# A decoder step with expert retrieval: VectorE's sum of a V row stands one dot product behind its place in the order, not four

### What is the reference?

```python
s = einsum('thpc,hpkc->thpk', q, sub_keys)          # two halves per head, 128 keys each
sv, si = top_k(s, 16)
cand = sv[:, :, 0, :, None] + sv[:, :, 1, None, :]  # 256 candidates
top_s, top_j = top_k(cand, 16)
eidx = take_along_axis(cand_idx, top_j)
gate = softmax(top_s)
u, v = u_tab[eidx], v_tab[eidx]
h = gelu(einsum('td,thkd->thk', xk, u))
coef = gate * h
out = einsum('thk,thkd->td', coef, v)               # the sum of V rows
```

### What does the change do?

One constant. It is the number of steps by which VectorE's sum of V row k of block b-1 stands behind step k of block b: that sum is placed right behind dot product (b, k + ROW_LAG). Which rows VectorE sums, and everything else, stays.

```diff
-ROW_LAG = 4
+ROW_LAG = 1
```

### What does the profiler show before the change?

The page is one execution under the profiler, slowest core; times in us unless marked ns, Lnnn a source line. Parts: engine busy times, 40 slices in busy tenths (PEclk is TensorE's granted clock), DMA queues, the critical chain, the costliest instruction groups (busy, mean ns, idle before and its releaser), DMA issues.

```text
span 3176.2 us, 25367 instructions
## 1 busy us (share of the span) xinstructions
PE 2676.5 (84%) x6793; PEld 1224.2 (39%) x6793; DVE 2292.5 (72%) x5567; ACT 814.6 (26%) x1953; POOL 2081.3 (66%) x2177
## 2 busy tenths in 40 slices
PE   8989998889968967777788897788978998778878
PEld 7754444333323323333344442333433343223322
DVE  8968678888886676787777776666667777666554
ACT  2243323222222121121122221332322222222212
POOL 2326666777766667667677776777777767776773
PEclk9999999999989999898899999999999999999999
DMA  5249999999999999999999999999999999999995
GB/s 148 70 151 395 366 380 401 390 401 401 401 355 361 371 385 376 357 367 379 366 383 406 404 409 409 409 398 401 407 410 409 407 393 410 409 409 406 408 409 192
DMA packets 392242, 1167.90 MB, mean 368 GB/s; under 512 B 35833, under 2 KB 117321, under 8 KB 392101
## 3 DMA queue, kind: packets, MB, share of 16 engines
q0 software_dynamic: 304128, 1107.43, 89.0%
q1 hardware_dynamic: 87440, 58.02, 6.2%
q10 hardware_dynamic: 533, 0.83, 0.1%
HBM read 1160.98 MB, written 5.15 MB: 367 GB/s over the span
## 4 chain that ended last, share of the span: by engine, by line
DMA 28%; PE 24%; DVE 18%; POOL 15%; issue 8%; ACT 1%; DVEq 0%; ACTq 0%; POOLq 0%
DMA ex_u_row<-in_u_tab_dram,ex_eidx 24%; PE ex_acc L1548 16%; POOL ex_v_row L1011 8%; DVE ex_u_row L1656 7%; POOL ex_u_row L1011 7%; PE ex_q L1284 3%; DMA ex_v_row<-in_v_tab_dram,ex_eidx 2%; PE ex_turn L1395 1%; PE ex_q L1335 1%; DMA ex_u_row<-in_u_tab_dram,ex_few_idx 1%; DVE m_mix L1733 1%; DVE ex_top_at L1573 1%; DVE ex_top_at L1566 1%; DVE ex_same L1567 1%; DVE ex_same L1593 1%
## 5 line engine op out<-in xcount | busy, mean ns | idle before, releaser
L1548 PE MATMUL ex_acc<-ex_v_row,ex_diag 128*128 128x512 f32 (+1 forms) x3952 | 1920.1, 629 | 458.7 <-DMA ex_v_row<-in_v_tab_dram,ex_eidx 270.4
L1656 DVE CUSTOM_DVE_ANT_0 ex_u_row<-ex_u_row,ex_xn 128x1024 f32<-128x1024 f32 x1056 | 1267.6, 1217 | 750.3 <-DMA ex_u_row<-in_u_tab_dram,ex_eidx 711.2
L1548 PEld LDWEIGHTS ex_acc<-ex_v_row,ex_diag 128*128 128x128 f32 (+1 forms) x3952 | 740.2, 197 | 1543.9 <-issue 1232.8
L1011 POOL DMA_INDIRECT ex_v_row<-in_v_tab_dram,ex_eidx x1024 | 975.5, 953 | 545.5 <-issue 245.0
L1011 POOL DMA_INDIRECT ex_u_row<-in_u_tab_dram,ex_eidx x1024 | 990.5, 967 | 382.4 <-issue 261.2
L1117 ACT ACTIVATE ex_diag<-m_ident,ex_coef 128x128 f32<-128x128 f32 x968 | 322.2, 392 | 500.1 <-DVE ex_coef L1647 260.5
L1284 PE MATMUL ex_q<-m_mix,m_wq 128*128 128x384 f32 (+3 forms) x832 | 237.5, 439 | 6.9 <-DMA m_wq<-in_w_q_dram 5.0
L1201 ACT ACTIVATE ex_hact<-ex_hdot 128x16 f32<-128x16 f32 x66 | 14.2, 216 | 798.3 <-DVE ex_hdot L1656 798.2
L1284 PEld LDWEIGHTS ex_q<-m_mix,m_wq 128*128 128x128 f32 x832 | 142.1, 192 | 105.4 <-issue 63.1
L1054 ACT ACTIVATE ex_score<-ex_s,ex_rstd 128x128 f32<-128x128 f32 (+1 forms) x144 | 42.3, 363 | 211.0 <-PE ex_s L1295 211.0
L1733 DVE SCALAR_TENSOR_TENSOR m_mix<-m_mix,m_taps 128x512 f32<-128x512 f32 x120 | 90.3, 753 | 0.5
(11 more groups left out here) (333 smaller groups left out, 1942.9 us busy)
## 6 DMA issues: line engine op xcount, KB each, us to landing
m_wq<-in_w_q_dram SPq DMA_DIRECT2D x36, 512.0 KB, 8.9
ex_u_row<-in_u_tab_dram,ex_eidx POOLq DMA_INDIRECT x1024, 9.5
ex_v_row<-in_v_tab_dram,ex_eidx POOLq DMA_INDIRECT x1024, 9.5
fr_w<-in_w_in_dram SPq DMA_DIRECT2D x12, 512.0 KB, 4.1
m_wq<-in_w_in_dram SPq DMA_DIRECT2D x12, 512.0 KB, 15.4
m_wq<-in_w_out_dram SPq DMA_DIRECT2D x8, 512.0 KB, 15.3
m_mix<-in_w_ple_gate_dram SPq DMA_DIRECT2D x8, 512.0 KB, 14.1
out_y_prompt_dram<-m_wq SPq DMA_DIRECT2D x7, 512.0 KB, 6.7
```

The source lines that it names most:

```text
L1011: pool.indirect_dma_start(out=row[:, :], out_offset=None, in_=table, in_offset=bass.IndirectOffsetOnAxis(ap=picks(b)[:, k:k + 1], axis=0)) ...
L1548: last = nc.tensor.matmul(acc[0:rows(t), half, :], diag[:, tensor_sums(n) % DIAGS, 0:rows(t)], v_row[n % V_RING][:, half * HALF_D:(half + ...
L1656: nc.vector.tensor_tensor_reduce(out=u_row[n % U_RING][:, :], in0=u_row[n % U_RING][:, :], in1=xn[:, :], scale=1.0, scalar=0.0, op0=ALU.mu ...
```

### What were the times without the change?

| | before |
|---|---|
| median of 3 runs | 3177.04 us (3172.73 to 3177.28) |
| the profiled execution's own time | 3177.97 us |
| span of its profile | 3176.2 us |
| PE (TensorE) busy | 2676.5 us, 84% |
| DVE (VectorE) busy | 2292.5 us, 72% |
| POOL (GpSimd) busy | 2081.3 us, 66% |
| ACT (ScalarE) busy | 814.6 us, 26% |
| DMA traffic | 1167.90 MB, mean 368 GB/s |
| V rows summed by VectorE into the residual (L1673) | 56, 71.8 us busy, mean 1281 ns, from 912.2 us to 1632.4 us |

### What happened to the run time?

The edit saved 1.5% of the run time.

| | before | after |
|---|---|---|
| median | 3175.34 us (3170.91 to 3177.28, 8 runs) | 3127.13 us (3125.30 to 3130.18, 7 runs) |
| the profiled execution's own time | 3177.97 us | 3131.89 us |
| span of its profile | 3176.2 us | 3130.1 us |
| PE busy | 2676.5 us | 2665.2 us |
| DVE busy | 2292.5 us | 2291.1 us |

The ratio is 0.9851, 95% interval 0.984 to 0.9862: 48 us less. VectorE's busy time and the bytes are the same and TensorE's fell by 11 us only, so the gain is time in which things waited.

What follows compares the result with a forecast made beforehand. The prediction took the DMA rate as the next limit once V slots free sooner. From gains of 69 us (DMA rate) or 57 us (waits), less about a third, it took 43 us: 3177 - 43 = 3134 us, range 3108 to 3163 us.

Steps and rivals of the forecast that it cites:

- It frees slots, and that is the gain: VectorE's sums of V rows, 912 to 1634 us: no work goes away, slots of 56 sums free three dot products sooner.
- A sum ahead of the ranking takes the long wait away: In a burst where a gather waited 6.11 us, row 1 is summed before the ranking, its data expected to be there.
- The slots of 56 sums are asked for about six dot products behind their sums instead of three: V slots of VectorE's sums: the longer distance to the next request was to bridge VectorE's bursts of top-k work.
- The forecast of 43 us: Whole kernel: gain predicted after uneven bursts, weight loads and moved waits keep about a third; faster by over 0.2% had 0.91.
- Blocked V gathers starve VectorE's dot products: VectorE's dot products, 912 to 1634 us: blocked V gathers hold back U gathers behind them; wait for U rows 175.7 us.
- a ceiling of 69 us from the DMA rate: The 740 us where VectorE sums: at 406 instead of 368 GB/s they would take 671 us, 69 us less.
- one of 57 us from the waits: GpSimd's V gathers waited 118 us for other engines there against 61 us in the later stretch, giving 57 us.
- The deduction: Off the gain in that stretch: uneven bursts, weight loads and waits moving to TensorE's slots or dot products keep about a third.
- The way to the other side: Block starts: earlier sums delay dot products, U slots free later, 1 us in each of 16 blocks, 3193 us; slower had 0.03.

### Why the time fell, and where the prediction was right and wrong

The kernel went from 3175 to 3127 us, ratio 0.9851 (0.984 to 0.9862); the forecast was 3134 us in a range of 3108 to 3163.

**The main cause.** GpSimd issues U and V gathers in one order, and a V gather waits for the sum of the V row seven before it. Before the change the sum of row 1 in blocks 18 to 29 stood behind VectorE's ranking (a burst of top-k work of some 6 us), and GpSimd waited for that sum 64.0 us in 12 blocks, up to 6.4 us each, with the gathers of U rows stuck behind. Moving this one sum of each block ahead of the ranking, and no other, took the kernel from 3174.1 to 3143.8 us, and the blocks concerned from 559.3 to 523.0 us, all that the full change gave there (522.1). The other 12 us came from blocks 14 to 17 (184.1 to 172.2 us), where the waits for row 3 fell from 20.7 to 4.7 us. Row 3 did not cross the ranking: its sum moved from the fourth dot product behind it to the first, and the blocks took 184.1, 175.5, 171.2 and 172.2 us with the sums four, three, two and one steps behind. There the distance behind the burst is what paid.

**"It frees slots, and that is the gain": right.** With VectorE's sums in the new order, but each V gather into such a slot held back until the dot product behind which the sum used to stand, the kernel took 3183.6 us against 3174.1: no gain.

**"A sum ahead of the ranking takes the long wait away": right for row 1.** Moving the ranking of these blocks two steps back, behind the sum of row 1, and no sum at all, gave 20 us as well (3155.4 against 3175.3). The data of the V rows was there too: after the change VectorE's 56 sums have 0.0 us of idle time before them.

**"The slots of 56 sums are asked for about six dot products behind their sums instead of three": wrong.** The count takes GpSimd and VectorE to be at the same step, but GpSimd runs ahead. Before the change, in the burst of 6.11 us, it was ready to issue the gather of its step 8 at 1372.2 us, when VectorE had done dot product 3: the slot was asked for in the midst of the ranking, ahead of two more dot products and of the sum, which began at 1376.45 us. After the change GpSimd asked for row 4's slot at 1349.9 us, as its sum began. So what counts is what VectorE still has to do before the sum. The runs bear this out: moving all sums but row 1 of blocks 18 to 29, 44 of 56, made the kernel 4 us slower (3178.3 against 3174.1), and sums two steps behind gave the same 3127 us as one step. Neither the number of sums nor six dot products of distance sets the gain; most of it lies in the first sum behind the coefficients and its place against the ranking. The forecast of 43 us didn't use that count, but was taken from the waits as a whole, and so came out well.

**"Blocked V gathers starve VectorE's dot products, as their wait of 175.7 us for U rows shows": only in part.** That wait fell to 145.3 us only, and where TensorE alone sums V rows and no slot waits for VectorE it was larger before the change already (1650 to 2390 us):

```profile
DVE ex_u_row L1656 <- DMA ex_u_row<-in_u_tab_dram,ex_eidx: 231.4, 163, 3.9
```

So VectorE's wait for U rows is no measure of what held slots cost; GpSimd's waits and the rate of the gathers are.

**The size: 43 us forecast, 48 measured.** I had a ceiling of 69 us from the DMA rate (368 to 406 GB/s in the 740 us from 900 to 1640 us) and one of 57 us from the waits. The rate rose to 397 GB/s only. GpSimd's V gathers waited 118 us for the two engines before and 56 us after in the same 740 us, which is 62 us less, a little more than the 57 us taken. The deduction, for which no row gave a price, was the term that was off: from the two ceilings of 57 and 69 us I took away 14 and 26, and the measurement leaves 9 and 21. The waits for TensorE's slots did rise, but from 22.0 to 29.5 us only.

**The way to the other side: it exists, smaller, and was outweighed.** I had named earlier sums that delay the next dot products, 16 us in all, if nothing is regained. With the new order and the slots held back to the old step that condition was met, and the kernel was 9 us slower than before. That doesn't tell a delay of the dot products from gathers that are held up by sums, which the last section shows.

**What limits it now.** In the stretch of the change the DMA share rose from 0.97 to 1.02, the value that it has where TensorE alone sums. One more step of earliness gives nothing, as two steps against one show. That the DMA rate is the limit was read from this, not tested.

### What carries over to other kernels?

When one queue issues into two rings of buffers in turn, look for the single consumer that holds a slot across a burst of other work on its engine, and put that consumer in front of the burst; a view of waits gives their sum, but only matching each wait to the instruction that ended it tells which of the sums matter (here 12 of 56). A fall of the issuing engine's waits was mostly worth seven tenths to all of its length here, although the DMA engines were 0.97 busy: 69 us less wait for VectorE gave 48 us with the full change, 33 gave 30 with row 1 alone, 26 gave 19 with all sums three steps behind, and 20 gave 20 with the ranking moved. But it is no rule: with all sums but row 1 moved the waits fell by 20 us as well, and the kernel was 4 us slower. Price such a change by the stretch next to it that lacks the wait, and keep a cost for putting more work of the busy engine early.

### What did the runs show of the hardware?

An indirect gather is issued by GpSimd in 0.94 us, but in up to 2 us when it starts while VectorE's sum is running. Before the change, 30 gathers between 880 and 1680 us took over 1.2 us, and 27 of them lay beside one of the 56 sums (1.28 us each). One of them, in GpSimd's timeline:

```profile
1351.29 0.94 POOL L1011 DMA_INDIRECT ex_v_row<-in_v_tab_dram,ex_eidx  x1 [0.31 <-PE ex_acc L1548]
1352.53 1.98 POOL L1011 DMA_INDIRECT ex_u_row<-in_u_tab_dram,ex_eidx  x1 [0.30 <-DVE ex_hdot L1656]
1354.81 0.94 POOL L1011 DMA_INDIRECT ex_v_row<-in_v_tab_dram,ex_eidx  x1 [0.30 <-issue]
```

and VectorE's at the same time:

```profile
1351.27 1.22 DVE L1656 CUSTOM_DVE_ANT_0 ex_u_row<-ex_u_row,ex_xn 128x1024 f32<-128x1024 f32 x1 [1.32 <-DMA ex_u_row<-in_u_tab_dram,ex_eidx]
1352.42 0.08 DVE L1656 DVE_READ_ACCUMULATOR2_ANT ex_hdot<- 128x1 f32 x1
1352.42 1.28 DVE L1673 SCALAR_TENSOR_TENSOR m_hT<-ex_v_row,ex_coef,m_hT 128x1024 f32<-128x1024 f32 x1
```

The gather beside the dot product (its second input, ex_xn, stands in PSUM) took 0.94 us, and the one beside the sum (both inputs in SBUF) 1.98 us.

Which of the two starts first decides. The gather of 1.98 us began 0.11 us behind the sum and ended 0.81 us after the sum's end. The same holds for each of the 28 gathers before the change that began 0.10 to 1.15 us behind the start of a sum: they ended 0.80 to 0.82 us after its end, so they took from 0.95 us (begun as the sum was about to end) to 1.99 us. The 31 gathers that a sum overlapped but that began ahead of it, or less than 0.1 us behind its start, took 0.93 to 0.94 us. After the change it was the same for 38 and 39 gathers. Beside dot products it does not happen: of 214 gathers that began 0.1 to 1.0 us behind the start of one (760 to 1800 us, before the change) none took over 1.0 us. So in these traces a sum that is running holds a gather back until it ends, and a gather that is under way is not touched.

The Trainium skill, page "SBUF — State Buffer", section "Who interferes with whom", says that a VectorE instruction with two SBUF inputs contends with a GpSimd instruction that reads SBUF, and that one with at most one SBUF input, outside the two-port modes, doesn't. If the gather counts as such an instruction (it reads its row numbers, ex_eidx, from SBUF), these rows agree with it, 1.98 against 0.94 us. No run here varied the place of an input by itself. What the long gathers took over 0.94 us came to 18.6 us before the change, 21.1 us after it, 27.2 us with the new order and the slots held back, and 37.3 us with all sums moved but row 1 (gathers over 1.2 us, 880 to 1680 us). The last two are the kernels that were slower than before, by 9 and 4 us, so it may be what VectorE's earlier sums cost there; that was not tested.
